# One load of tile 1's x, a last output tile finished in halves, and first and last FFN columns that run before their token scale

## The edit

- The x of tile 1 is loaded once, chunk by chunk, into the eight `acc` buffers during unit 0 (`xa`), and both the squares and `uf` read it there. The first convolution's `ci` waits for that `uf`.
- In unit 0 and in the last unit (`PRE`) the first eleven columns run on the input times the gain alone (`pu`, a ScalarE copy). The gate result is multiplied by the token scale from PSUM (`gs`) before Silu; up is not scaled, and the eight down results of the first half are multiplied by the scale instead (`rm`) before the residual. Columns 11 to 21 use `uf` as before. At most three such groups run ahead of the statistics matmul.
- In the norm before the second FFN (`DIRECT`) the last chunk's square goes to the statistics matmul as bf16 and is not summed first.
- The last four down products of the last unit (`HALVED`) are computed for the first 320 tokens and then for the last 320, and the final norm, its scaling and its store run for each half. The Ln table is loaded ahead by a tiny activation (`yld`).
- The warm-up matmuls at the start are 8 and 6 instead of 8, 12, 20 and 2 in each step of the first gate.
- The scheduler's estimates for DMAs change (latency 6.0 instead of 5.0; a staged load 4.0 instead of 1.7, no longer chained to the one before).

```diff
+PRE = (0, LQ)
+
+DIRECT = ("W",)
+
+HALVED = (4, 5, 6, 7)
...
-    LAT = {"pe": 0.2, "act": 0.12, "dve": 0.12, "sp": 5.0}
+    LAT = {"pe": 0.2, "act": 0.12, "dve": 0.12, "sp": 6.0}
...
+                if self.unscaled and pool is not self.stats and self.unscaled + len(pool[i]) > 3:
+                    continue
...
+            own = n in DIRECT and k == KC - 1
+            o.add("act", ("sq", n, t, k), act_us(t), [src(k)] + (rs_freed_by((n, t)) if k == 0 else []),
+                  ring="fs" if k else None, until=("st", n, t) if own else ("sum", n, t, k))
+        ns = KC - (n in DIRECT)
+        for k in range(1, ns):
...
+        if n in DIRECT:
+            o.add("pe", ("st", n, t), pe_ns(6, t), [("lo", n, t), ("sq", n, t, KC - 1)])
+        else:
...
+            need = [("pu" if pre and f == 0 else "uf", q, k) for k in range(KC)] if f == 0 or (pre and f == FH) else []
+            o.add("pe", ("gate", q, f), pe_ns(16, t), need)
             o.add("pe", ("up", q, f), pe_ns(16, t))
-            o.add("act", ("silu", q, f), act_us(t), [("gate", q, f)], ring="ff", until=("act", q, f))
+            if pre and f < FH:
+                o.add("dve", ("gs", q, f), dve_us(t), [("gate", q, f), norm_of], 0, ring="ff", until=("act", q, f))
+                o.add("act", ("silu", q, f), act_us(t), [("gs", q, f)])
+            else:
+                o.add("act", ("silu", q, f), act_us(t), [("gate", q, f)], ring="ff", until=("act", q, f))
...
+            if pre and hf == 0:
+                o.main += [[(g, q, f)] for f in range(FH) for g in ("gate", "up")]
+            else:
+                o.main += [[("gate", q, f), ("up", q, f)] for f in range(hf * FH, (hf + 1) * FH)]
...
+                if pre and hf == 0:
+                    o.add("dve", ("rm", q, d), dve_us(t), [("down", q, hf, d)], ring="fs", until=("res", q, hf, d))
+                    o.add("dve", ("res", q, hf, d), dve_us(t), [("rm", q, d), have])
...
+        o.add("act", ("yld", 0), 1.5, [("silu", q, FC - 1)])
+        for h in range(2):
+            for d in HALVED:
+                o.add("pe", ("dh", d, h), pe_ns(11, t))
+                o.main.append([("dh", d, h)])
+                o.add("dve", ("rh", d, h), dve_us(t) / 2, [("dh", d, h)])
+                own = d == KC - 1
+                o.add("act", ("yq", d, h), act_us(t) / 2, [("rh", d, h), ("yld", 0)], ring="fs",
+                      until=("yst", h) if own else ("ys", d, h))
+                if not own:
+                    o.add("dve", ("ys", d, h), dve_us(t) / 2, [("yq", d, h), ("sum", "Y", t, d - 1) if d == first else ("ys", d - 1, h)], 1)
+            o.add("act", ("yhi", h), act_us(t) / 2, [("ys", KC - 2, h)], ring="fs", until=("yst", h))
+            o.add("dve", ("ylo", h), dve_us(t) / 2, [("yhi", h)], 1)
+            o.add("pe", ("yst", h), pe_ns(3, t), [("ylo", h), ("yq", KC - 1, h)])
+            o.stats.append([("yst", h)])
+            o.add("act", ("yln", h), act_us(t) / 2, [("yst", h)])
+            o.add("act", ("yex", h), act_us(t) / 2, [("yln", h)])
+            for k in range(KC):
+                o.add("dve", ("yf", k, h), dve_us(t) / 2, [("yex", h)], 3)
+            for c in range(4):
+                o.add("sp", ("yo", c, h), 3.3, [("yf", 2 * c + 1, h)])
...
+        if t == 1:
+            for k in range(KC):
+                o.add("sp", ("xa", k), 3.0, [("act", 0, XA_AFTER(k))])
+            norm("x", t, lambda k: ("xa", k), 4)
+        for k in range(KC if t > 1 else 0):
...
+        if QOF[m, 2] in PRE:
+            for k in range(KC):
+                o.add("act", ("pu", QOF[m, 2], k), act_us(m), [("hw", m, k), ("oa", m, KC - 1)])
...
+    if 0 in PRE:
+        for k in range(KC):
+            o.add("act", ("pu", 0, k), act_us(0), [("hx", 0, k // 2)])
...
+        def pu_at(q, k, n):
+
+            return uT[0][:, k, 0:n] if q == 0 else acc_lo(k, UNITS[q][0])[:, 0:n]
...
-            pe.wait_ge(*done("sum", "x", 0, 3))
-            warm(12)
+            pe.wait_ge(*done("pu", 0, 0))
+            warm(6)
...
-                    if ev == ("st", "x", 0):
-                        warm(20)
...
+                if kind == "dh":
+                    h = ev[2]
+                    for k in range(FH):
+                        last = pe.matmul(ps[:, h * BANK:h * BANK + n], lhsT=w[:, k * 128:(k + 1) * 128],
+                                         rhs=half(a_f(k, t), h), start=(k == 0), stop=(k == FH - 1))
+                    last.then_inc(s_step["dh"], 1)
+                    continue
...
+                        first = q in PRE and f < FH
+                        if kind == "gate" and f == 0 and first:
+                            pe.wait_ge(*done("pu", q, k))
+                        elif kind == "gate" and f == (FH if q in PRE else 0):
                             pe.wait_ge(*done("uf", q, k))
-                        rhs = u_of(q)[:, k, :]
+                        rhs = pu_at(q, k, TL[t]) if first else u_of(q)[:, k, :]
...
-                    if ev == ("gate", 0, 0):
-                        warm(2)
...
+                    act.activation(out=pu_at(q, k, TL[t]), in_=hT[:, k, 0:TL[t]], func=AF.Copy,
+                                   scale=vcol((V_FFN1 if w == 1 else V_FFN2) + k)).then_inc(mine, 1)
...
+                elif kind == "rm":
+                    _, q, d = ev
+                    t, w = UNITS[q]
+                    dve.wait_ge(*done("down", q, 0, d))
+                    if o.prior[ev]:
+                        dve.wait_ge(*done(*o.prior[ev]))
+                    r = rs[RS_OF["x" if w == 1 else "W", t]][:, 0:TL[t]]
+                    dve.tensor_tensor(out=two(fs_at(ev, TL[t])), in0=two(r), in1=ps3(("down", q, 0, d)),
+                                      op=ALU.mult).then_inc(mine, 1)
...
+                elif kind == "gs":
+                    _, q, f = ev
+                    t, w = UNITS[q]
+                    dve.wait_ge(*done("gate", q, f))
+                    dve.wait_ge(*done("ex", "x" if w == 1 else "W", t))
+                    if o.prior[ev]:
+                        dve.wait_ge(*done(*o.prior[ev]))
+                    r = rs[RS_OF["x" if w == 1 else "W", t]][:, 0:TL[t]]
+                    dve.tensor_tensor(out=two(ff_at(ev, TL[t])), in0=two(r), in1=ps3(("gate", q, f)),
+                                      op=ALU.mult).then_inc(mine, 1)
...
+                elif kind == "xa":
+                    k = ev[1]
+                    sp.wait_ge(*done("act", 0, XA_AFTER(k)))
+                    a = KC * TOFF[1] + k * TL[1]
+                    sp.dma_start(out=acc[k][:, 0:TL[1]], in_=x_d[:, a:a + TL[1]]).then_inc(s_xa[k], 16)
```

More of the change, by code:

```diff
@@ L272, in run @@
                 self.close(ev, start, self.todo[ev][1], "pe")
+                if ev[0] == "st":
+                    self.unscaled = 0
+                elif self.unscaled or (ev[0] == "gate" and ev[1] in PRE and ev[2] == 0):
+                    self.unscaled += 1
             else:
@@ L302, in psum_freed_by @@
         return ("mean", t) if n == "L0" else ("var", t) if n == "L1" else ("ln", n, t)
+    if kind == "yst":
+        return ("yln",) + rest
+    if kind == "dh":
+        return ("rh",) + rest
+    if kind == "gate" and rest[0] in PRE and rest[1] < FH:
+        return ("gs",) + rest
+    if kind == "down" and rest[0] in PRE and rest[1] == 0:
+        return ("rm", rest[0], rest[2])
     return ({"gate": "silu", "up": "act", "down": "res", "av": "glu", "ag": "tha", "bx": "bxc", "bc": "cx",
@@ L307, in stg_count @@
 def stg_count():
-    return [(t, p, k) for t in range(1, NT) for p in range(2) for k in range(KC)]
+    return [(t, p, k) for t in range(2, NT) for p in range(2) for k in range(KC)]
 STG = stg_count()
@@ L337, in rs_freed_by, with XA_AFTER @@
     i = seq.index(n)
[L338 removed]
+    return last_scale(seq[i - 1]) if i else []
+def XA_AFTER(k):
+    return 2 * k + 1
 def make_order():
@@ L388, in ffn, with last_part @@
             x_norm(UNITS[q + 1][0], q)
+    def last_part():
+        q, t = LQ, LT
+        first = HALVED[0]
+        for k in range(first):
+            o.add("act", ("sq", "Y", t, k), act_us(t), [("res", q, 1, k)] + (rs_freed_by(("Y", t)) if k == 0 else []),
+                  ring="fs" if k else None, until=("sum", "Y", t, k))
+            if k:
+                o.add("dve", ("sum", "Y", t, k), dve_us(t), [("sq", "Y", t, k), ("sq", "Y", t, 0) if k == 1 else ("sum", "Y", t, k - 1)], 2)
+        o.add("act", ("yld", 0), 1.5, [("silu", q, FC - 1)])
[19 more added lines that the diff above has]
+                o.add("sp", ("yo", c, h), 3.3, [("yf", 2 * c + 1, h)])
     def x_norm(t, q):
         prev = ("up", q, FC - 1)
-        for k in range(KC):
+        if t == 1:
[3 more added lines that the diff above has]
+        for k in range(KC if t > 1 else 0):
             for p in range(2):
@@ L537, in ready @@
         r = base_ready(groups)
-        s = slot_free()
+        s = slot_free() if takes_slot(groups[0]) else 0.0
```

(54 more changed lines are left out.)

160 lines of the change are left out of this document (126 added, 34 removed).

## The program it belongs to

```python
def rmsnorm(x, g):
    return x * rsqrt(mean(x * x, axis=-1) + EPS) * g

def swiglu(x, w_gate, w_up, w_down):
    return (silu(x @ w_gate) * (x @ w_up)) @ w_down

h = x                                                    # (8, 4096, 1024) float32
h = h + 0.5 * swiglu(rmsnorm(h, ffn1_norm), ...)         # hidden width 2816
z = rmsnorm(h, mix_norm) @ w_in                          # 7168 columns
a_val, a_gate, b_B, b_C, b_x, g_a, g_b = split(z)
a = causal_depthwise_conv(a_val * sigmoid(a_gate), a_dw_w) + a_dw_b      # 31 taps
y_a = silu(layernorm(a)) @ a_w_out
y_b = (b_B * causal_depthwise_conv(b_C * b_x, b_conv_w)) @ b_w_out       # 3 taps
h = h + (sigmoid(g_a) * y_a + sigmoid(g_b) * y_b) @ w_o
h = h + 0.5 * swiglu(rmsnorm(h, ffn2_norm), ...)
return rmsnorm(h, final_norm)
```

## Where the time went without the edit

| | before |
|---|---|
| median of 3 runs | 3123.24 us |
| profiled execution | 3121.57 us |
| its span, slowest core | 3120.0 us |
| TensorE (PE) busy | 3007.9 us, 96% |
| VectorE (DVE) busy | 2386.3 us, 76% |
| ScalarE (ACT) busy | 775.1 us, 25% |
| PE waits for the low part of a statistics sum (L753) | 46.9 us in 4 waits, the longest 26.3 us |
| PE waits for `uf` or `um` (L1010) | 19.9 us in 30 waits |
| matmuls in 10 us at full pace, tiles of 640 (at 160 us) | 76, clock 1.00 |
| matmuls in 40 us at full pace, tiles of 640 (at 3040 us) | 297, clock 1.00 |
| matmuls in 40 us at full pace, tiles of 960 (at 240 us) | 200, clock 1.00 |
| share of DMA engines busy, 30 to 60 us | 1.00 to 1.03 |
| VectorE busy in 40 us, at 240 us / at 560 us | 40.0 us / 14.8 us |
| VectorE busy in 40 us, at 100 us / at 3040 us | 9.1 us / 7.9 us |

### One profiled run, no edit

How to read it: one execution, slowest core, us unless ns; L and a number is a source line. 1 busy time by engine, 2 the same in 40 slices (tenths; PEclk the granted TensorE clock), 3 DMA queues, 4 the chain that set the end, 5 groups by cost and what they waited for, 6 DMA issues and landing times.

```text
span 3120.0 us, 47160 instructions; the slowest of 8 cores (3111.0 to 3120.0 us)
## 1 busy us (share of the span) xinstructions
PE 3007.9 (96%) x17136; PEld 1676.4 (54%) x17136; DVE 2386.3 (76%) x2445; ACT 775.1 (25%) x998; POOL 317.0 (10%) x604
## 2 busy tenths in 40 slices
PE   7969999899999999999999999999999999999897
PEld 4735556666544444444455444444675545556575
DVE  3249999499999943999998625999997259999423
ACT  3112124241211331412213312312214131123211
POOL 1100111111100100010110100010111000111010
PEclk9979999999999999999999999999999999999898
DMA  9885669967954667554874657455887564659673
GB/s 200 119 183 78 98 99 152 172 125 127 211 88 66 126 96 160 106 84 69 165 146 80 128 90 163 79 92 94 181 130 130 105 123 72 103 86 178 118 123 79
DMA packets 113648, 376.52 MB, mean 121 GB/s; under 512 B 11920, under 2 KB 12048, under 8 KB 113424
## 3 DMA queue, kind: packets, MB, share of 16 engines
q0 software_dynamic: 86400, 277.91, 57.3%
q1 hardware_dynamic: 26880, 95.43, 9.8%
q10 hardware_dynamic: 144, 0.17, 0.0%
HBM read 617.78 MB, written 33.55 MB: 209 GB/s over the span
## 4 chain that ended last, share of the span: by engine, by line
PE 88%; DVE 4%; issue 3%; DMA 3%; ACT 1%; DVEq 0%; SPq 0%; ACTq 0%
PE ps L792 87%; DMA region<-xT 3%; DVE uT L1010 1%; DVE acc L1026 1%; ACT fs L832 1%; DVE rs L982 1%; DVE hT L974 0%; PE ps L737 0%; PE ps L753 0%; PE ps L754 0%; DVE hT L1132 0%; ACT L855 0%; DVE fs L987 0%; DVE region L1086 0%; ACT fs L846 0%
## 5 line engine op out<-in xcount | busy, mean ns | idle before, releaser
L792 PE MATMUL ps<-uT,wslot 128*128 128x480 bf16 (+2 forms) x11520 | 2040.7, 338 | 35.9 <-DVE uT L1010 19.9
L792 PEld LDWEIGHTS ps<-uT,wslot 128*128 128x128 bf16 x11520 | 1126.7, 98 | 932.4 <-issue 69.0
L1026 DVE SCALAR_TENSOR_TENSOR acc<-abuf,vecs_sb,acc 128x640 f32<-128x640 f32 (+2 forms) x1200 | 1224.3, 1074 | 19.3 <-ACT acc L889 5.8
L792 PE MATMUL ps<-region,wslot 128*128 128x320 bf16 (+2 forms) x4160 | 730.6, 336 | 2.1 <-DVE region L1102 2.1
L1146 POOL DMA_DIRECT2D wslot<-wpack x600 | 316.8, 528 | 2759.9 <-PE ps L792 2721.9
L792 PEld LDWEIGHTS ps<-region,wslot 128*128 128x128 bf16 x4160 | 406.9, 98 | 315.7 <-issue 2.7
L809 ACT ACTIVATE ff<-ps 128x640 f32<-128x640 f32 (+2 forms) x220 | 187.5, 852 | 944.2 <-PE ps L792 922.4
L963 DVE TENSOR_TENSOR region<-ff,ps 128x640 bf16<-128x640 f32 (+2 forms) x220 | 222.2, 1010 | 158.5 <-PE ps L792 153.4
L792 PE MATMUL ps<-acc,wslot 128*128 128x320 bf16 (+2 forms) x1280 | 230.9, 337 | 3.7 <-ACT acc L910 3.0
L982 DVE TENSOR_TENSOR rs<-rs,fs 128x640 f32<-128x640 f32 (+2 forms) x140 | 140.7, 1009 | 83.2 <-ACT fs L832 82.0
L974 DVE SCALAR_TENSOR_TENSOR hT<-ps,hT 128x640 f32<-128x640 f32 (+2 forms) x160 | 162.0, 1013 | 50.2 <-PE ps L792 48.7
(11 more groups left out here) (57 smaller groups left out, 874.0 us busy)
## 6 DMA issues: line engine op xcount, KB each, us to landing
wslot<-wpack POOLq DMA_DIRECT2D x400, 512.0 KB, 6.3
wslot<-wpack POOLq DMA_DIRECT2D x160, 352.0 KB, 4.5
region<-xT SPq DMA_DIRECT2D x32, 480.0 KB, 10.2
wslot<-wpack POOLq DMA_DIRECT2D x40, 256.0 KB, 5.5
hT<-xT SPq DMA_DIRECT2D x8, 960.0 KB, 16.1
h<-hT SPq DMA_DIRECT2D x8, 960.0 KB, 7.3
hT<-h SPq DMA_DIRECT2D x8, 960.0 KB, 6.7
outT<-hT SPq DMA_DIRECT2D x8, 960.0 KB, 11.7
```

The source lines that it names most:

```text
L792: last = pe.matmul(ps[:, h * BANK:h * BANK + n], lhsT=lhs, rhs=rhs[:, h * n:(h + 1) * n], start=(k == 0), stop=(k == nk - 1))
L1026: dve.scalar_tensor_tensor(out=a, in0=ab_at(m, j, k, TL[m]), scalar=vcol(V_ADW + j * CA + k), in1=a, op0=ALU.mult, op1=ALU.add).then_inc(m ...
```

## Timing with the edit

Change in run time: -1.2%.

| | before | after |
|---|---|---|
| executions of one measurement | 3118.95, 3121.66, 3123.24 us | 3079.89, 3082.49, 3085.65 us |
| ratio, 95% interval | | 0.9876, 0.9854 to 0.9899 |
| median span of the eight cores, profiled execution | 3113.75 us | 3073.65 us |

In some executions one die ran at a lower clock; the times in this document leave those out. The change takes 1.24% off, about 39 us, where 66 were predicted.

A forecast was written before the change was run, and what follows sets the result against it. The prediction took TensorE (96% busy) to bound the kernel. Its terms 18, 30, 11 and 9 us sum to 68 us less, some kept back: 3057 us, range 3040 to 3079; faster by over 2% 0.58.

The forecast's parts named there:

- The start: Start of unit 0: first gate matmul at about 17 us instead of 36.49, column groups running before the scale; 18 us gained.
- The gap between units 0 and 1: Between units 0 and 1: tile 1's x read once into acc, so its norm is ready long before; 30 us gained.
- The VectorE-full stretch after unit 0 begins with the mixer input, so it moves with TensorE: After unit 0: VectorE's full stretch would come earlier along with TensorE; no separate size given.
- its unlikely case: Early start outruns weight loads, giving only 5 us; mixer's taps return 10 us: 3080 us. Within 2% had chance 0.39.
- Some of it kept back for the new order elsewhere: Outside the four places: the new order would keep back some of the 68 us sum; no separate size given.
- The last unit: Norm before the last unit: of 14.8 us lost, about 4 remain with three groups under the norm; 11 us gained.
- the end: Tail after the last residual: 11 us instead of 19.6, in halves with the table loaded early; 9 us gained.

## Afterwards

### Why the prediction was right in direction and wrong in size

The forecast was 3057 us and faster by over 2%; measured was 1.24%, ratio 0.9876. The main cause of the missing gain: closing TensorE's gap between the first two units let TensorE run ahead of VectorE's convolution, and TensorE then waited for what comes out of it. It was 49 us ahead of the kernel before at the end of unit 1 (this is called the lead below) but only 34 us ahead at the end of the first mixer's a_w_out columns: it waited 9.4 us for the Silu after the layer norm, and its first column then took 6.3 us instead of 2.3, one pair of matmuls behind each Silu. With eight of the 31 taps of tile 0 cut to 16 tokens and the layer norm free to move ahead, those columns ran at full pace, the lead stayed at 51 us and the kernel took 3063 to 3065 us, 52 to 53 less than the kernel before. With the same taps cut and the order kept, the wait stayed at 9.4 us and the ratio was 0.9867 instead of 0.9876. So it is shown that the end of VectorE's chain makes the stop; how much a better order alone would do, with the full taps, was not run.

- **The start, forecast 18 us: 14.3.** The run of groups ahead of the scale came about as described. Gate matmuls began at 18.07 us (17 forecast), after 4.2 us of waiting for the first weight slab. The first groups ended at 22.6, 25.1 and 27.3 us where 2.2 us each had been assumed, the first one so at about half of full pace, and after the pause TensorE went on at 30.96 us. But the reason for the late start was only in part the scale: with nothing but the single load of tile 1's x put into the kernel before, unit 0 ended 8.4 us earlier, because ScalarE no longer stood 8.9 us for a load of tile 1 ahead of tile 0's last four squares. So about 6 of the 14.3 us are left for the columns ahead of their scale, a difference and not a run of its own. The granted clock of 30 to 40 us was 0.83, a mean of its two levels (1.2 and 2.4 GHz), after the 2.8 us of waiting. The Trainium skill, "TensorE: Matmul & The Clock Gate", Part 1, says that an idle array falls to 1.2 GHz; the trace agrees.
- **The gap between units 0 and 1, forecast 30 us: 35.** Right. The waits for the low part of a statistics sum fell from 46.9 to 2.8 us, and the lead grew from 14.3 to 49.3 us. With the single load of tile 1's x alone it grew as much, from 8.4 to 43.3 us.
- **"The VectorE-full stretch after unit 0 begins with the mixer input, so it moves with TensorE": the step that failed.** The mixer input did come earlier, but the first tap began only 31 us earlier (197.5 instead of 228.5 us, medians of the eight cores) and the layer norm's statistics 27 us, while TensorE's own work before a_w_out moved by 49. Between first tap and statistics VectorE was full in both kernels, busy for 295 of 301 us before and 297 of 306 us after, so it couldn't catch up. In the kernel before, the stop between the units had held TensorE back and so hidden how little VectorE was ahead: the statistics ended 27 us before the last b_w_out column, and no wait for the Silu followed. After the change that margin is 5 us, from the statistics matmuls to the first a_w_out matmul it takes 17 us (504.2 to 521.5 us), and TensorE stands. With the single x load put alone into the kernel before, the first tap moved by 25 us against TensorE's 43, and the lead fell in the same place from 43 to 29 us. The prediction had priced this return at 10 us, but only in its unlikely case; it measured 15.
- **"Some of it kept back for the new order elsewhere": 11 us, where 2 had been kept back (the sum was 68 us, the forecast 66).** The scheduler's new DMA estimates put three squares of tile 2's staged x ahead of the fifth square of tile 0's second FFN norm, where one stood before. Those pieces came late, and in queues that are served in order they held up ScalarE, VectorE and through a PSUM slot TensorE: from tile 0's last w_o column to unit 2's first gate column 39.4 us instead of 29.4, of which TensorE stood idle 11.8 instead of 6.0 us. With the old estimates put back and all else kept, that took 27.5 us and the kernel 3066.65 us, a ratio of 0.9839 instead of 0.9876. With only those squares moved behind the norm it took 32.0 us. The Trainium skill, "PSUM — Partial Sum Buffer", section "Engine vs sequencer instructions", says that the queues of ScalarE and VectorE are strict FIFO; the trace agrees, with 12.5 us in which VectorE stood before one sum while the residual behind it was due.
- **The last unit, forecast 11 us: 10.8, and the end, forecast 9 us: 6.** The lead grew from 23.0 to 33.8 us over the norm before the last unit, and to 40.1 at the end of the spans. The tail itself came out as forecast: from the last half residual at 3073.77 us to the end of the span are 10.3 us, where 11 were assumed and the kernel before took 19.6. But TensorE's last half columns are held up by 1.5 us of waiting ahead of the statistics matmuls of the first half and by these matmuls, and the last half residual waits about a microsecond behind final scalings of the first half. Neither part of the change was run alone.
- **Left open.** Between unit 2 and unit 8 the lead falls by 5 us, with the old estimates too, and by 2.6 us where the single x load stood alone in the old kernel; around tile 4's mixer it grows by 5 us. I did not test what does either.

The terms as measured, in order of time: start 14.3, gap 35.0, stop at a_w_out -14.9, w_o to the end of unit 2 -11.1, up to unit 8 -5.1, tile 4's mixer 4.8, last unit 10.8, end 6.3: 40.1 us of the median span.

### What to carry to other kernels

When a stop of the bounding engine is removed, ask which other engine was catching up during it: compare how far each of the two moves, and at their next meeting point subtract the difference, less the slack that was there. Here TensorE moved by 49 us and VectorE's statistics by 27, a difference of 22. The slack in the kernel before was 12: from the statistics to the first a_w_out matmul were 28.6 us, of which the work between takes 16.7. That leaves 10 us, and 9.4 were seen; the rest of the 15 us is the first column, paced by the Silus, and the lower clock. Where a scheduler orders in-order queues from estimated durations, a changed estimate is a change of its own: look which operation now stands ahead of one that frees a PSUM slot. An experiment that takes work away must let the order follow, or it measures the order; and when the order follows, it measures both.

### What the runs showed of the hardware that I had not expected

- The kernel before with the single x load alone gained 8 us already in unit 0: the first statistics ended at 22.3 instead of 30.0 us. The x of tile 0 had landed almost as early before (17.3 and 16.4 us); what went was a wait of 8.9 us that a load of tile 1 caused in ScalarE's queue, ahead of tile 0's squares.
- A switch of ScalarE's table cost 1.28 us and hardly anything more: at 637.09 us of the kernel before an activation of 0.97 us began, the table load followed at 638.08, the next activation at 639.38. The Trainium skill, "ScalarE: Activation LUTs", section "What ACT_TABLE_LOAD costs", has 1283 ns for the load and a drain of 1380 ns besides; the load agrees, the drain isn't seen here.
- The cores of the changed kernel drift apart, though all run the same instructions on equal sizes: 3 us of spread among the eight up to tile 0's w_o, 18 us at unit 8. It grows in steps, from 3 to 7 us between tile 0's w_o and unit 2 and from 11 to 15 us in the same place of tile 1, where staged loads are waited for. TensorE's idle time differs by 8 us in all; what makes the rest was not looked into.
